# Whole expert matrices in 16 KB rows for the middle pairs of expert rounds

## The chip, the cores and the metric

The kernel runs on one core of a Trainium2 chip, in one launch. The metric is the device time of that launch in microseconds (us). Five engines of the core matter here: TensorE (PE in the profile, with its weight loads as PEld), VectorE (DVE), ScalarE (ACT), GpSimd (POOL) and SyncE (SP). SP computes nothing; it issues the transfers (DMAs) that bring weights from the chip's main memory into SBUF, the on-chip memory of 128 partitions. Sixteen DMA engines carry them out.

## What is computed

Two layers of a decoder trunk on 256 tokens of width 1024, in float32. Each layer has three attention branches, a mixture of experts and a small per-layer embedding. The change touches the mixture of experts alone: each token goes to two of 32 experts, and each expert is a gated MLP of three matrices.

```
h  = rmsnorm(x)                                   # 256 x 1024
group -> top-1 of 4, expert -> top-2 of its 8     # router
y  = (silu(xb @ w_gate_e[e]) * (xb @ w_up_e[e])) @ w_down_e[e]
x += sum over the two experts of weight * y
# w_gate_e, w_up_e: 2 x 32 x 1024 x 512;  w_down_e: 2 x 32 x 512 x 1024
```

One matrix of one expert is 2 MB. A layer has 32 x 3 of them, 201 MB, and every one is read once.

## The kernel before, in words

The program is written by hand: each engine has its own list of instructions, and semaphores order them. Each layer first runs its attention part from weights that stream through a ring of three slots; then come the expert rounds.

**Rounds and pairs.** A round takes four experts (`TILES` = 4) with room for 32 tokens each (`CAP` = 32). TensorE holds the four token blocks side by side: the tokens of expert j are 32 of the 128 columns of `xgT`, and the results stand in 32 of the 128 partitions of a PSUM bank. Two rounds make a pair, which is one turn of a loop on PE (`expert_round`, L1202, in the loop at L1251), on DVE (L2067) and on ACT. With 32 experts a layer has four pairs (`FIRST_PAIRS`), and more only if an expert has more tokens than fit.

**Chunks.** A round's weights are six chunks of 4 MB: two for gate, two for up, two for down. A chunk holds one half of the matrix of each of the four experts, and `load_expert_chunk` (L593) issues four DMAs for it, one for each expert: 128 partitions, 8 KB in each (a row of the matrix's layout is 16 KB in main memory, and a chunk takes its first or its second half). There are four chunk slots in SBUF (`expert_slot`, three in `work`, one in `ring`). SP waits until the chunk that lay in a slot four chunks ago has been used (`s_ex_used`) and then issues the next four DMAs; `s_ex` counts what has landed, 16 for each DMA. SP loads the first pair before its loop (L605 to L617) and each later pair in the loop at L618.

**TensorE in a round.** `expert_in` (L1190) waits for a chunk and issues 16 matmuls of 32 columns by 512, over four blocks k of the contraction and the four experts j, the experts innermost:

```
for k in range(4):
    for j in range(TILES):
        last = mm(ps[CAP * j:CAP * (j + 1), bank, :], xgT[:, 4 * c + k, CAP * j:CAP * (j + 1)],
                  in_slot(n)[:, j, k, :], start=(c + k == 0), stop=(c == 1 and k == 3))
```

In float32 each matmul shows as two records, so 32 for a chunk. After gate and up come the scattering of the round before (L1186), the gathering of the next round's tokens (L1180), transposes (L1221, L1225), and two chunks of down matmuls (L1236). DVE and ACT take gate and up out of PSUM (L1599, L2085, L1278).

**The plan.** How many pairs a layer has is computed on DVE from the router's result (L1974 to L1993) and written as integers to a table `tbl`. `plan` (L529) loads one of them into a register: the pairs before this layer, the number of pairs, the last pair, and the expert of each place.

Of the kernel before, what the change touches and what calls it, by code (L numbers as in the profile page):

```python
# [29 lines left out]
ALU = mybir.AluOpType  # L30
# [3 lines left out]
P = 128  # L34
# [3 lines left out]
KT = D // P  # L38
# [10 lines left out]
E = 32  # L49
# [3 lines left out]
FT = FF // P  # L53
CAP = 32
TILES = P // CAP
FIRST_PASS = E // TILES
OVERFLOW = 16
UNITS = E + OVERFLOW

CHUNKS = 12  # L60
FIRST_PAIRS = FIRST_PASS // 2
# [109 lines left out]
def _build(nc, a, ctx):  # L171
# [119 lines left out]
    def expert_slot(n):  # L291
        i = n % 4
        if i == 2:
            return ring_flat[:, 0:CHUNK_N]
        i = min(i, 2)
        return work[:, i * CHUNK_N:(i + 1) * CHUNK_N]

    def in_slot(n):
        return expert_slot(n).rearrange("p (j k n) -> p j k n", j=TILES, k=4)

# [9 lines left out]
    xgT = M.take(KT, P)  # L310
# [213 lines left out]
    s_out = signal("out_stored")  # L524


    BEFORE, PAIRS_AT, LAST = UNITS, UNITS + 1, UNITS + 2

    def plan(eng, L, at, lo, hi):  # L529


        return eng.value_load(tbl[0:1, bass.ds(L * 64 + at, 1)], min_val=lo, max_val=hi)
# [17 lines left out]
    @block.sync  # L550
    def _(sp):
        sp.dma_start(posi[:, :], a["positions"].rearrange("(t p) -> p t", p=P),
                     allow_slow_non_contiguous=True).then_inc(s_posi.sem, 16)
        sp.dma_start(x[:, :, :], a["x"].rearrange("(t p) d -> p t d", p=P)).then_inc(s_x0.sem, 16)
        sp.dma_start(tab[:, 0:FIRST_N], a["tables"][:, 0:FIRST_N]).then_inc(s_tab0.sem, 16)
        w_gate = a["w_gate_e"].rearrange("l e (p k) n -> (l e) p (k n)", k=KT)
        w_up = a["w_up_e"].rearrange("l e (p k) n -> (l e) p (k n)", k=KT)
        w_down = a["w_down_e"].rearrange("l e (p k) n -> (l e) p (k n)", k=FT)

        def one(ap, i):  # L560

            return ap[bass.ds(i, 1)]

        with sp.Fori(0, L_N) as L:

            sp.wait_ge(s_par_used.sem, s_par_used.at(L, 1))
            sp.dma_start(cols[:, :], one(a["cols"], L).rearrange("l p n -> (l p) n")).then_inc(s_par.sem, 16)
            sp.dma_start(rows[:, :], one(a["rows"], L).rearrange("l n -> (l n)").partition_broadcast(P)
                         ).then_inc(s_par.sem, 16)
            src = one(a["wa2"], L).rearrange("l k n -> (l k) n")  # L570
            sp.wait_ge(s_zero.sem, 1)
            for j in range(4):
                sp.dma_start(wa2[32 * j + 16:32 * (j + 1), :], src[0:RANK, :]).then_inc(s_par.sem, 16)
            sp.dma_start(ba_b[:, :], src[RANK:RANK + 1, :]).then_inc(s_par.sem, 16)

            def load_static(j):
                name, c0, n = STATIC[j]
                kt = slot_view(j).shape[1]
                src = one(a[name], L)[:, :, c0:c0 + n]
                if name == "w_o":  # L580
                    src = src.rearrange("l (k p) n -> p (l k) n", p=P)
                else:
                    src = src.rearrange("l (p k) n -> (l p) k n", k=kt)
                sp.dma_start(slot_view(j), src).then_inc(s_slot[j % 3].sem, 16)

            for j in range(BEFORE_MOE):

                if j != J_AQ:
                    sp.wait_ge(s_static_used.sem, chunk_used(L, j - 2 if j in (0, 1, J_BK) else -3 if j == 2 else j - 3))
                load_static(j)  # L590
            sp.dma_start(w_ple, one(a["w_ple"], L).rearrange("l (p k) n -> (l p) k n", k=2)).then_inc(s_wple.sem, 16)

            def load_expert_chunk(n, experts):  # L593

                half = n % 2
                matrix = (w_gate, w_up, w_down)[n % 6 // 2]
                place = expert_slot(n).rearrange("p (j n) -> p j n", j=TILES)
                for j in range(TILES):
                    src = one(matrix, experts[j])[:, :, half * 2048:(half + 1) * 2048].rearrange("l p n -> (l p) n")
                    sp.dma_start(place[:, j], src).then_inc(s_ex[n % 4].sem, 16)  # L600

            first = [[L * E + TILES * r + j for j in range(TILES)] for r in range(2)]

            sp.wait_ge(s_mg.sem, s_mg.at(L, 12))
            for n in (0, 1, 3):  # L605
                load_expert_chunk(n, first[0])
            sp.wait_ge(s_static_used.sem, chunk_used(L, J_WO1))
            load_expert_chunk(2, first[0])
            sp.wait_ge(s_tbl.sem, L + 1)
            base = plan(sp, L, BEFORE, 0, 4096)  # L610
            n_pairs = plan(sp, L, PAIRS_AT, FIRST_PAIRS, PAIRS_LIMIT)
            for n in range(4, CHUNKS):
                sp.wait_ge(s_ex_used.sem, CHUNKS * base + (n - 3))
                if n == CHUNKS - 1:

                    sp.wait_ge(s_units.sem, L + 1)
                load_expert_chunk(n, first[n // 6])  # L617
            with sp.Fori(0, n_pairs - 1) as g:  # L618
                prev = base + g
                for n in range(CHUNKS):  # L620
                    if n % 6 == 0:
                        experts = [L * E + plan(sp, L, 8 * g + (8 + TILES * (n // 6) + j), 0, E - 1)
                                   for j in range(TILES)]
                    sp.wait_ge(s_ex_used.sem, CHUNKS * prev + (n + CHUNKS - 3))
                    load_expert_chunk(n, experts)
            last = plan(sp, L, LAST, FIRST_PAIRS - 1, 4096)
            for j in (J_PG0, J_PG1):
                sp.wait_ge(s_ex_used.sem, CHUNKS * last + CHUNKS - 1)
                load_static(j)
        for t in range(T):  # L630

            sp.wait_ge(s_pg.sem, 4 * L_N + 2 * t + 2)
            sp.dma_start(a["out"].rearrange("(t p) d -> p t d", p=P)[:, t, :], x[:, t, :]).then_inc(s_out.sem, 16)
        sp.wait_ge(s_out.sem, 16 * T)
# [37 lines left out]
    def _(pe):  # L672
# [7 lines left out]
        with pe.Fori(0, L_N) as L:  # L680
# [506 lines left out]
                              start=False, stop=False, skip_group_check=True)  # L1187
                return last

            def expert_in(pp, r, up):  # L1190

                bank = 6 + up
                for c in range(2):
                    n = 6 * r + 2 * up + c
                    pe.wait_ge(s_ex[n % 4].sem, 192 * pp + 64 * (n // 4 + 1))
                    for k in range(4):
                        for j in range(TILES):
                            last = mm(ps[CAP * j:CAP * (j + 1), bank, :], xgT[:, 4 * c + k, CAP * j:CAP * (j + 1)],  # L1198
                                      in_slot(n)[:, j, k, :], start=(c + k == 0), stop=(c == 1 and k == 3))
                    last.then_inc(s_ex_used.sem, 1)  # L1200

            def expert_round(pp, gg, r):  # L1202

                pe.wait_ge(s_xg.sem, gg + L + (r + 1))
                pe.wait_ge(s_swT.sem, gg + (r + 1))
                expert_in(pp, r, 0)

                pe.wait_ge(s_hg.sem, gg + (r + 1))
                expert_in(pp, r, 1)

                pe.wait_ge(s_ye.sem, gg + (r + 1))
                scatter_tile(0)
# [17 lines left out]
                for c in range(2):  # L1230
                    n = 6 * r + 4 + c
                    pe.wait_ge(s_ex[n % 4].sem, 192 * pp + 64 * (n // 4 + 1))
                    for k in range(2):
                        for f in range(2):
                            for j in range(TILES):
                                last = mm(ps[CAP * j:CAP * (j + 1), 4 + f, :],  # L1236
                                          hgT[:, 2 * c + k, CAP * j:CAP * (j + 1)],
                                          down_slot(n)[:, j, k, f * 512:(f + 1) * 512],
                                          start=(c + k == 0), stop=(c == 1 and k == 1))
                    last.then_inc(s_ex_used.sem, 1)  # L1240
# [7 lines left out]
            base = plan(pe, L, BEFORE, 0, 4096)  # L1248
            last_pair = plan(pe, L, LAST, FIRST_PAIRS - 1, 4096)
            n_pairs = plan(pe, L, PAIRS_AT, FIRST_PAIRS, PAIRS_LIMIT)  # L1250
            with pe.Fori(0, n_pairs) as g:  # L1251
                pp = base + g
                for r in range(2):
                    expert_round(pp, 2 * pp, r)

            pe.wait_ge(s_ye.sem, 2 * last_pair + 3)
            for t in range(T):
# [267 lines left out]
    def _(dve):  # L1525
# [47 lines left out]
        for L in range(L_N):  # L1573
# [390 lines left out]
            def select(dst, at):  # L1964
# [20 lines left out]
            v.tensor_reduce(over_pairs, pair_at, AX.X, ALU.add)  # L1985
            dve.drain()
            ts(row_f[:, PAIRS_AT:PAIRS_AT + 1], over_pairs, float(FIRST_PAIRS), None, ALU.add)
            stt(out=row_f[:, LAST:LAST + 1], in0=over_pairs, scalar=float(FIRST_PAIRS - 1), in1=base_f[:, :], op0=ALU.add,
                op1=ALU.add)
            dve.drain()  # L1990
            v.tensor_copy(tbl[0:1, bass.ds(L * 64 + BEFORE, 3)], row_f[0:1, BEFORE:BEFORE + 3])
            ts(base_f[:, :], row_f[:, LAST:LAST + 1], 1.0, None, ALU.add)
            dve.drain().then_inc(s_tbl.sem, 1)  # L1993

# [150 lines left out]
```

## Time and profile before

| what | us |
|---|---|
| median of three runs (1791.57 to 1802.73) | 1802.03 |
| the profiled execution, its own time | 1792.59 |
| its span, from the first to the last instruction | 1790.7 |

The profile comes from one execution. The span is what the views add up to; the 1.9 us beside it are launch and end. The views name engines as above; "L1198" is line 1198 of the kernel. An arrow `work<-in_w_gate_e` is a destination and its source.

### The profile page before, as it was taken

What the parts mean: (1) busy time and instruction counts of PE and PEld (TensorE: products, weight loads), DVE (VectorE), ACT (ScalarE), POOL (GpSimd) and SP (SyncE); (2) the same over time, 40 slices, a digit from 0 to 9 for tenths busy, and PEclk for the clock granted to TensorE, in tenths of its full rate; (3) what the DMA queues carried; (4) which work ended last, traced back from release to release, by engine and by line L of the source; (5) the groups of instructions that cost most, each with busy time, mean ns of one, the idle gap of its engine ahead of it and who ended that gap; (6) DMA issues with size and microseconds to landing.
All of it is one profiled execution on the core that took longest, in us unless ns stands there. A gap on an engine that the chain in (4) does not pass through costs nothing.

```text
span 1790.7 us, 19469 instructions
## 1 busy us (share of the span) xinstructions
PE 1442.9 (81%) x7852; PEld 836.0 (47%) x7853; DVE 395.4 (22%) x755; ACT 223.9 (13%) x423; POOL 37.6 (2%) x36
## 2 busy tenths in 40 slices
PE   7999999997757665667899999999976566666668
PEld 6667888853212221222385677887522122212223
DVE  3442514134000000000244325141330000000002
ACT  1221312111000000000212222111200000000002
POOL 0011000000000000000000210000000000000000
PEclk9999999999787787887999999999998788878879
DMA  7332033397999999999452420334889999999992
GB/s 254 119 141 94 1 141 141 101 400 320 420 421 421 421 421 421 421 421 421 174 189 95 141 94 11 137 136 139 363 367 420 420 421 421 421 421 420 421 405 103
DMA packets 98640, 502.44 MB, mean 281 GB/s; under 512 B 7778, under 2 KB 10340, under 8 KB 48148
## 3 DMA queue, kind: packets, MB, share of 16 engines
q1 hardware_dynamic: 98068, 498.79, 69.4%
q0 software_dynamic: 512, 2.81, 0.4%
q8 instruction: 42, 0.69, 0.2%
q14 instruction: 18, 0.15, 0.0%
HBM read 500.53 MB, written 1.05 MB: 280 GB/s over the span
## 4 chain that ended last, share of the span: by engine, by line
PE 55%; DMA 32%; SPq 10%; DVE 1%; issue 1%; ACT 1%; DVEq 0%; ACTq 0%
PE ps L697 12%; DMA work<-in_w_gate_e 10%; DMA work<-in_w_down_e 10%; DMA work<-in_w_up_e 10%; PE ps L1015 9%; SPq L600 9%; PE ps L1198 6%; PE ps L1034 5%; PE ps L718 5%; PE ps L1120 3%; PE ps L1236 2%; PE ps L853 1%; PE ps L865 1%; PE ps L1153 1%; PE ps L1186 1%
## 5 line engine op out<-in xcount | busy, mean ns | idle before, releaser
L1198 PE MATMUL ps<-work 128*32 128x512 f32 x1536 | 261.9, 845 | 185.1 <-DMA work<-in_w_gate_e 92.7
L1278 ACT ACTIVATE work<-ps 128x512 f32<-128x512 f32 (+3 forms) x208 | 109.5, 552 | 1144.6 <-PE ps L1221 398.8
L1198 PEld LDWEIGHTS ps<-work 128*32 128x32 f32 x1536 | 60.0, 147 | 384.2 <-issue 162.7
L697 PE MATMUL ps<-ring,hT 128*128 128x512 f32 (+2 forms) x576 | 220.7, 540 | 3.9 <-DVE hT L1592 3.9
L1015 PE MATMUL ps<-hT,ring 128*128 128x256 f32 x768 | 169.1, 380 | 0.0
L1599 DVE SCALAR_TENSOR_TENSOR work<-work,ps 128x512 f32<-128x512 f32 (+1 forms) x44 | 32.3, 735 | 571.9 <-ACT work L1278 571.9
L697 PEld LDWEIGHTS ps<-ring,hT 128*128 128x128 f32 x576 | 105.6, 196 | 106.4 <-issue 102.6
L1015 PEld LDWEIGHTS ps<-hT,ring 128*128 128x128 f32 x768 | 145.3, 190 | 20.9 <-issue 1.4
L1198 PE MATMUL ps<-ring,work 128*32 128x512 f32 x512 | 87.9, 850 | 73.7 <-DMA ring<-in_w_gate_e 45.8
L1236 PE MATMUL ps<-work 128*32 128x512 f32 x768 | 99.2, 663 | 35.7 <-DMA work<-in_w_down_e 28.9
L1198 PEld LDWEIGHTS ps<-ring,work 128*32 128x32 f32 x512 | 23.5, 149 | 137.8 <-issue 137.8
L1034 PE MATMUL ps<-work,ring 128*128 128x256 f32 x384 | 85.1, 380 | 2.9 <-ACT work L1278 2.9
L718 PE MATMUL ps<-hT,ring 128*128 128x256 f32 x384 | 83.7, 380 | 2.0 <-DMA ring<-in_w_in 1.0
L1034 PEld LDWEIGHTS ps<-work,ring 128*128 128x128 f32 x384 | 72.6, 190 | 13.2 <-issue 3.5
L718 PEld LDWEIGHTS ps<-hT,ring 128*128 128x128 f32 x384 | 72.6, 190 | 12.2 <-DMA ring<-in_w_in 1.2
L1236 PEld LDWEIGHTS ps<-work 128*32 128x32 f32 x768 | 24.9, 119 | 103.8 <-issue 60.4
L1180 PEld LDWEIGHTS ps<-work,h 128*128 128x128 f32 x576 | 67.1, 192 | 8.6 <-issue 8.1
L1186 PE MATMUL ps<-hT,work 128*128 128x512 f32 x144 | 66.6, 605 | 2.3 <-ACT hT L1278 2.3
L2085 DVE SCALAR_TENSOR_TENSOR work<-work,ps 128x512 f32<-128x512 f32 x16 | 11.0, 687 | 258.3 <-PE ps L1198 258.0
L1180 PE MATMUL ps<-work,h 128*128 128x128 f32 x576 | 67.2, 275 | 0.0
L1120 PE MATMUL ps<-ring,work 128*128 128x512 f32 x128 | 55.7, 594 | 2.1 <-issue 2.1
L1186 PEld LDWEIGHTS ps<-hT,work 128*128 128x128 f32 x144 | 25.9, 189 | 44.7 <-issue 40.6
(270 smaller groups left out, 1069.4 us busy)
## 6 DMA issues: line engine op xcount, KB each, us to landing
work<-in_w_gate_e SPq DMA_DIRECT2D x96, 1024.0 KB, 26.3
work<-in_w_up_e SPq DMA_DIRECT2D x96, 1024.0 KB, 26.9
work<-in_w_down_e SPq DMA_DIRECT2D x96, 1024.0 KB, 26.7
ring<-in_w_in SPq DMA_DIRECT2D x26, 2048.0 KB, 8.1
ring<-in_w_up_e SPq DMA_DIRECT2D x32, 1024.0 KB, 25.5
ring<-in_w_gate_e SPq DMA_DIRECT2D x32, 1024.0 KB, 25.1
ring<-in_w_down_e SPq DMA_DIRECT2D x32, 1024.0 KB, 27.2
ring<-in_w_o SPq DMA_DIRECT2D x4, 2048.0 KB, 7.7
```

Of the source, the lines that this page charges most:

```text
L600: sp.dma_start(place[:, j], src).then_inc(s_ex[n % 4].sem, 16)
L697: last = mm(ps[:, bank, at:at + n], hT[:, k, t * P:(t + 1) * P], w[:, k, c0:c0 + n], start=(k == 0), stop=(k == w.shape[1] - 1))
L718: last = mm(ps[:, b, (m % 2) * SEQ:(m % 2 + 1) * SEQ], w[:, k, m * P:(m + 1) * P], hT[:, k, :], start=(k == 0), stop=(k == KT - 1))
L1015: last = mm(ps[:, i, b * SEQ:(b + 1) * SEQ], w[:, k, c0:c0 + P], hT[:, k, :], start=(k == 0), stop=(k == KT - 1))
L1034: last = mm(ps[:, 2 + i, b * SEQ:(b + 1) * SEQ], w[:, k, c0:c0 + P], yT[:, k, :], start=(k == 0), stop=(k == 3))
L1120: last = mm(ps[:, bank, :], mergedT[:, k, t * P:(t + 1) * P], w[:, k, :], start=(k == 0), stop=(k == KT - 1))
L1180: last = mm(ps[:, 4 + k // 4, (k % 4) * P:(k % 4 + 1) * P], h_block(t, k), sel[:, t].rearrange("p j s -> p (j s)"), start=(t == 0), stop=( ...
L1186: last = mm(ps[:, 2 * t + f, :], selwT[:, t * P:(t + 1) * P], ye[:, f * 512:(f + 1) * 512], start=False, stop=False, skip_group_check=True)
L1198: last = mm(ps[CAP * j:CAP * (j + 1), bank, :], xgT[:, 4 * c + k, CAP * j:CAP * (j + 1)], in_slot(n)[:, j, k, :], start=(c + k == 0), stop ...
L1236: last = mm(ps[CAP * j:CAP * (j + 1), 4 + f, :], hgT[:, 2 * c + k, CAP * j:CAP * (j + 1)], down_slot(n)[:, j, k, f * 512:(f + 1) * 512], s ...
L1278: return nc.scalar.activation(*args, **kw)
L1599: return stt(out=out, in0=half_tanh, scalar=1.0, in1=gated, op0=ALU.add, op1=ALU.mult)
```

## The change

The pairs between the first and the last take another kind of chunk. It holds the whole matrix of two experts instead of half of the matrix of four: chunk c of gate, up or down has experts 2c and 2c+1. `load_whole_chunk` issues four DMAs for it as well, two for each expert: one for partitions 0 to 63, one for partitions 64 to 127, each with 16 KB in a partition. On PE `expert_in` and the down part get a branch `whole`: all eight blocks k (for down: both halves f and all four k) for two experts, again 16 matmuls a chunk. The pairs' loops on SP and PE are split into first pair, loop, last pair, and DVE writes one more integer to the table, the pair before the last.

```
+            def load_whole_chunk(n, experts):
+
+                matrix = (w_gate, w_up, w_down)[n % 6 // 2]
+                place = expert_slot(n).rearrange("p (j n) -> p j n", j=TILES // 2)
+                for j in range(TILES // 2):
+                    for rows_ in (slice(0, P // 2), slice(P // 2, P)):
+                        src = one(matrix, experts[2 * (n % 2) + j])[:, rows_, :].rearrange("l p n -> (l p) n")
+                        sp.dma_start(place[rows_, j], src).then_inc(s_ex[n % 4].sem, 16)
...
-            with sp.Fori(0, n_pairs - 1) as g:
+            with sp.Fori(0, n_pairs - 2) as g:
                 prev = base + g
...
                     sp.wait_ge(s_ex_used.sem, CHUNKS * prev + (n + CHUNKS - 3))
-                    load_expert_chunk(n, experts)
+                    load_whole_chunk(n, experts)
+            prev = plan(sp, L, NEXT_TO_LAST, FIRST_PAIRS - 2, 4096)
+            for n in range(CHUNKS):
...
+                sp.wait_ge(s_ex_used.sem, CHUNKS * prev + (n + CHUNKS - 3))
+                load_expert_chunk(n, experts)
...
-                    for k in range(4):
-                        for j in range(TILES):
+                    for k in range(KT if whole else 4):
+                        for j in range(TILES // 2 if whole else TILES):
+                            if whole:
+                                at = CAP * (2 * c + j)
+                                last = mm(ps[at:at + CAP, bank, :], xgT[:, k, at:at + CAP], whole_slot(n, KT)[:, j, k, :],
+                                          start=(k == 0), stop=(k == KT - 1))
+                                continue
...
+                    if whole:
+                        for f, k in [(f, k) for f in range(2) for k in range(FT)]:
+                            for j in range(TILES // 2):
+                                at = CAP * (2 * c + j)
+                                last = mm(ps[at:at + CAP, 4 + f, :], hgT[:, k, at:at + CAP],
+                                          whole_slot(n, FT)[:, j, k, f * 512:(f + 1) * 512],
+                                          start=(k == 0), stop=(k == FT - 1))
+                        last.then_inc(s_ex_used.sem, 1)
+                        continue
...
-            with pe.Fori(0, n_pairs) as g:
-                pp = base + g
+            for r in range(2):
+                expert_round(base, 2 * base, r, False)
+            with pe.Fori(0, n_pairs - 2) as g:
+                pp = base + g + 1
                 for r in range(2):
-                    expert_round(pp, 2 * pp, r)
+                    expert_round(pp, 2 * pp, r, True)
+            for r in range(2):
+                expert_round(last_pair, 2 * last_pair, r, False)
...
-            stt(out=row_f[:, LAST:LAST + 1], in0=over_pairs, scalar=float(FIRST_PAIRS - 1), in1=base_f[:, :], op0=ALU.add,
-                op1=ALU.add)
+            for at, less in ((LAST, 1), (NEXT_TO_LAST, 2)):
+                stt(out=row_f[:, at:at + 1], in0=over_pairs, scalar=float(FIRST_PAIRS - less), in1=base_f[:, :],
+                    op0=ALU.add, op1=ALU.add)
```

On SP, in the loop over the pairs after the first, the DMAs of up and down stood like this before (`work` and `ring` are the slots; 128x2048 is partitions by floats, so 8 KB in each of 128):

```order
L600 DMA ring<-in_w_up_e 128x2048 [waits expert_chunk_used]
L600 DMA ring<-in_w_up_e 128x2048 x3
L624 REGISTER_ALU
L600 DMA work<-in_w_up_e 128x2048 [waits expert_chunk_used]
L600 DMA work<-in_w_up_e 128x2048 x3
L624 REGISTER_ALU
L600 DMA work<-in_w_down_e 128x2048 [waits expert_chunk_used]
L600 DMA work<-in_w_down_e 128x2048 x3
```

At the same place, in the loop over the middle pairs, there now stand:

```order
L612 DMA ring<-in_w_up_e 64x4096 [waits expert_chunk_used]
L612 DMA ring<-in_w_up_e 64x4096 x3
L636 REGISTER_ALU
L612 DMA work<-in_w_up_e 64x4096 [waits expert_chunk_used]
L612 DMA work<-in_w_up_e 64x4096 x3
L636 REGISTER_ALU
L612 DMA work<-in_w_down_e 64x4096 [waits expert_chunk_used]
L612 DMA work<-in_w_down_e 64x4096 x3
```

The number of DMAs, their size of 1 MB, their waits and their order are the same; each reaches 64 partitions instead of 128.

On PE the end of the code for one pair was this before, the down part of its second round:

```order
L1229 REGISTER_ALU [waits act_taken]
L1236 MATMUL ps<-ring,work 32x512 [waits expert_slot2_loaded,gathered_taken]
L1236 MATMUL ps<-ring,work 32x512 x15
L1236 MATMUL ps<-work 32x512 [waits expert_slot3_loaded]
L1236 MATMUL ps<-work 32x512 x15
L1251 REGISTER_ALU
L1251 COMPARE_AND_BRANCH
```

Now the first pair ends there, and the loop over the middle pairs begins with code of its own for gate:

```order
L1269 MATMUL ps<-work 32x512 [waits expert_slot3_loaded]
L1269 MATMUL ps<-work 32x512 x15
L1286 UNCONDITIONAL_BRANCH
L1286 ISA
L1229 REGISTER_ALU [waits gathered_taken]
L1214 ISA [waits weighted_selection_taken]
L1219 MATMUL ps<-work 32x512 [waits expert_slot0_loaded]
L1219 MATMUL ps<-work 32x512 x15
```

The waits and the count of 16 matmuls a chunk stay; L1219 goes over two experts and eight k where L1198 goes over four experts and four k.

## Rows read from the trace of the kernel before

**Rows 1.** The page: the span in 40 slices (part 2)
```profile
PE   7999999997757665667899999999976566666668
...
PEclk9999999999787787887999999999998788878879
DMA  7332033397999999999452420334889999999992
GB/s 254 119 141 94 1 141 141 101 400 320 420 421 421 421 421 421 421 421 421 174 189 95 141 94 11 137 136 139 363 367 420 420 421 421 421 421 420 421 405 103
```

**Rows 2.** The page: the chain that ended last, by engine (part 4)
```profile
PE 55%; DMA 32%; SPq 10%; DVE 1%; issue 1%; ACT 1%; DVEq 0%; ACTq 0%
```

**Rows 3.** Busy time by stretch, with granted clock, DMA share and GB/s, expert rounds
```profile
core 0: us, PE busy (x) PEld busy (x) DVE busy (x) ACT busy (x) POOL busy (x), PEclk, DMA share, GB/s
...
540.00:600.00 60.00, 40.92 (x242) 13.48 (x235) 3.99 (x9) 2.60 (x4) 0.00 (x0) 0.75 1.01 421
600.00:660.00 60.00, 37.72 (x250) 13.32 (x242) 3.99 (x9) 2.60 (x4) 0.00 (x0) 0.85 1.01 421
...
1420.00:1480.00 60.00, 39.55 (x246) 13.34 (x242) 3.99 (x9) 2.60 (x4) 0.00 (x0) 0.80 1.01 421
```

**Rows 4.** What PE waited for: us in total, times, longest us
```profile
PE ps L1198 <- DMA work<-in_w_gate_e: 92.7, 20, 6.3
PE ps L1198 <- DMA work<-in_w_up_e: 88.4, 22, 5.0
```

**Rows 5.** The page: expert DMAs by issue, count, size, us to landing (part 6)
```profile
work<-in_w_gate_e SPq DMA_DIRECT2D x96, 1024.0 KB, 26.3
...
ring<-in_w_up_e SPq DMA_DIRECT2D x32, 1024.0 KB, 25.5
```

**Rows 6.** Timeline of a middle round, layer one: start us, us, engine, line
```profile
555.60 5.34 PE L1236 MATMUL ps<-work 128*32 128x512 f32 x32 [2.29 <-DMA work<-in_w_down_e]
...
575.50 6.21 PE L1198 MATMUL ps<-work 128*32 128x512 f32 x32 [3.85 <-DMA work<-in_w_gate_e]
...
585.46 6.34 PE L1198 MATMUL ps<-work 128*32 128x512 f32 x32 [3.76 <-DMA work<-in_w_up_e]
...
595.44 6.47 PE L1198 MATMUL ps<-work 128*32 128x512 f32 x32 [3.64 <-DMA work<-in_w_up_e]
...
601.84 3.70 PE L1186 MATMUL ps<-hT,work 128*128 128x512 f32 x8
...
605.38 3.73 PE L1180 MATMUL ps<-work,h 128*128 128x128 f32 x32
...
610.68 3.64 PE L1236 MATMUL ps<-ring,work 128*32 128x512 f32 x32 [0.87 <-ACT work L1278]
```

**Rows 7.** DMA packets and queue share, 480 to 780 us (8 KB rows)
```profile
DMA packets 17339, 126.25 MB, mean 421 GB/s; under 512 B 1929, under 2 KB 1929, under 8 KB 1929
...
q1 hardware_dynamic: 17337, 126.23, 101.3%
```

**Rows 8.** The same, 168.7 to 176 us: one 2 MB w_in DMA, 2 KB rows
```profile
DMA packets 1040, 2.10 MB, mean 287 GB/s; under 512 B 16, under 2 KB 16, under 8 KB 1040
...
q1 hardware_dynamic: 1040, 2.10, 82.2%
```

**Rows 9.** The same, 144 to 151 us: one 2 MB w_br_c DMA, 16 KB rows
```profile
DMA packets 144, 2.10 MB, mean 300 GB/s; under 512 B 16, under 2 KB 16, under 8 KB 16
...
q1 hardware_dynamic: 144, 2.10, 79.6%
```

**Rows 10.** The planning step on DVE (line 1988): count, duration ns min/median/max
```profile
L1988 DVE SCALAR_TENSOR_TENSOR ring<-ring,base_f x2: 148/149/150, 403.7 to 1294.4; 128x1 f32<-128x1 f32 x2
```

More of the change, by code:

```diff
@@ L296, in expert_slot, with whole_slot @@
         return work[:, i * CHUNK_N:(i + 1) * CHUNK_N]
+    def whole_slot(n, rows):
+        return expert_slot(n).rearrange("p (j k n) -> p j k n", j=TILES // 2, k=rows)
     def in_slot(n):
@@ L524, in _build @@
     s_out = signal("out_stored")
-    BEFORE, PAIRS_AT, LAST = UNITS, UNITS + 1, UNITS + 2
+    BEFORE, PAIRS_AT, LAST, NEXT_TO_LAST = UNITS, UNITS + 1, UNITS + 2, UNITS + 3
     def plan(eng, L, at, lo, hi):
@@ L624, in _ @@
                     sp.wait_ge(s_ex_used.sem, CHUNKS * prev + (n + CHUNKS - 3))
-                    load_expert_chunk(n, experts)
+                    load_whole_chunk(n, experts)
+            prev = plan(sp, L, NEXT_TO_LAST, FIRST_PAIRS - 2, 4096)
+            for n in range(CHUNKS):
+                if n % 6 == 0:
+                    experts = [L * E + plan(sp, L, 8 * n_pairs + (TILES * (n // 6) + j - 8), 0, E - 1)
+                               for j in range(TILES)]
+                sp.wait_ge(s_ex_used.sem, CHUNKS * prev + (n + CHUNKS - 3))
+                load_expert_chunk(n, experts)
             last = plan(sp, L, LAST, FIRST_PAIRS - 1, 4096)
@@ L1188, in scatter_tile, with expert_in @@
                 return last
-            def expert_in(pp, r, up):
+            def expert_in(pp, r, up, whole):
                 bank = 6 + up
@@ L1200, in expert_in, with expert_round @@
                     last.then_inc(s_ex_used.sem, 1)
-            def expert_round(pp, gg, r):
+            def expert_round(pp, gg, r, whole):
                 pe.wait_ge(s_xg.sem, gg + L + (r + 1))
                 pe.wait_ge(s_swT.sem, gg + (r + 1))
-                expert_in(pp, r, 0)
+                expert_in(pp, r, 0, whole)
                 pe.wait_ge(s_hg.sem, gg + (r + 1))
-                expert_in(pp, r, 1)
+                expert_in(pp, r, 1, whole)
                 pe.wait_ge(s_ye.sem, gg + (r + 1))
@@ L1987, in _ @@
             ts(row_f[:, PAIRS_AT:PAIRS_AT + 1], over_pairs, float(FIRST_PAIRS), None, ALU.add)
-            stt(out=row_f[:, LAST:LAST + 1], in0=over_pairs, scalar=float(FIRST_PAIRS - 1), in1=base_f[:, :], op0=ALU.add,
-                op1=ALU.add)
+            for at, less in ((LAST, 1), (NEXT_TO_LAST, 2)):
+                stt(out=row_f[:, at:at + 1], in0=over_pairs, scalar=float(FIRST_PAIRS - less), in1=base_f[:, :],
+                    op0=ALU.add, op1=ALU.add)
             dve.drain()
-            v.tensor_copy(tbl[0:1, bass.ds(L * 64 + BEFORE, 3)], row_f[0:1, BEFORE:BEFORE + 3])
+            v.tensor_copy(tbl[0:1, bass.ds(L * 64 + BEFORE, 4)], row_f[0:1, BEFORE:BEFORE + 4])
             ts(base_f[:, :], row_f[:, LAST:LAST + 1], 1.0, None, ALU.add)
```

## Prediction

> **What bounds the kernel now.** I read the page's slices first. Between slices 10 and 19, and again from 31 on, the DMA engines are busy in nine tenths or more of the time and move 420 or 421 GB/s, whatever TensorE does beside them [rows 1]. These are the expert rounds of the two layers. The chain that ended last gives DMA 32% of the span [rows 2]. The table of stretches says the same more sharply: DMA share 1.01 and 421 GB/s in every 60 us, while TensorE is busy for 38 to 41 of the 60 [rows 3]. TensorE waits for gate and up chunks 42 times in one slot group alone, up to 6.3 us each [rows 4]. In the timeline one chunk begins every 9.96 us (575.50, 585.46, 595.44) [rows 6], and 4 x 1024 KB at 421 GB/s is 9.96 us too. So in this stage the time is the bytes divided by the DMA rate. TensorE has a reserve, and SP issues long ahead: an expert DMA lands 26 us after its issue, more than two chunks later [rows 5].
>
> **How much is changed.** The page has 96 + 96 + 96 DMAs into `work` and 3 x 32 into `ring`, each 1 MB [rows 5]: 384, so 96 chunks, 8 pairs, 4 in each layer. The first and last pair keep their form; two pairs in each layer change: 4 x 12 = 48 chunks, which now take 48 x 9.96 = 478 us. Whatever the change does to the DMA rate acts on these 478 us.
>
> **Packets.** A row goes out as one packet. For 8 KB: 101.3% of 16 engines over 300 us is 4862 us, by 17339 - 1929 = 15410 packets 315.5 ns each [rows 7]. For 2 KB: 82.2% x 16 x 7.3 = 96.0 us by 1024 packets, 93.8 ns each, the start of a lone DMA included [rows 8]. The line through both has a slope of 36.95 ns for a KB, which makes 611 ns for 16 KB, against 631 for two of 8 KB: 3.1% less, -14.9 us on 478. The other bound is the row that has 16 KB packets: 79.6% x 16 x 7 = 89.2 us by 128, 696 ns each, 10% more, +49 us [rows 9]. But it too holds the start of a lone DMA; against the 96.0 us of the 2 KB rows, on equal terms, it is 7% better. I stay near the line and take -10 us, if nothing else changes.
>
> **Where the packets go.** This is the term that decides. Now each DMA reaches all 128 partitions, 128 packets, 8 on each of 16 engines. Afterwards each reaches 64 partitions, and SP issues the lower and the upper half one behind the other. Every transfer of size in the trace goes to 128 partitions, so no row shows what 16 engines do when they write to half of them. The bounds are these. If the 421 GB/s are set by the engines or by main memory, a chunk stays at 9.96 us. If they are set by the way into the partitions, 16 engines share half of it, the rate falls to half of 421, and a chunk takes 19.9 us, twice 9.96. A little less is possible, because two engines that take turns on one way hide the gap between each other's packets: 16 KB at 36.95 ns a KB is 591 ns, two engines 1182, four packets each make 4.73 us for a DMA and 18.9 us for a chunk. Three things make me take the shared way. The rate is a flat 420 to 421 whatever matrix, slot or layer is loaded [rows 1, 3], as a fixed path of transfer gives it. I assume, though no row tells it, that an engine works its queue in order: then the second half's DMA can't use the free half before the engine has finished its share of the first, and all are in the same half at nearly the same time. And an engine that gets ahead soon waits: SP issues only about 26 us ahead [rows 5], and a new DMA then starts on all engines at once, in step again. I take 19.2 us, between 18.9 and 19.9: 48 x (19.2 - 9.96) = +443 us.
>
> The Trainium skill has a rule that speaks against this change: its page "SBUF — State Buffer", section "Door 1: The DMA port swizzle", says that partitions 0 to 63 reach only 8 of the 16 ports that DMA has into SBUF, and gives 196 GB/s measured for 1 MiB against 328 for all 128. By these two figures a chunk would take 16.7 us, an estimate, and the kernel about 2115 us. The page "DMA: Bandwidth & Descriptors", section "Rules for kernel authors", adds that two transfers to disjoint halves go one behind the other. No run here shows either yet.
>
> **TensorE.** A chunk keeps 16 matmuls, 32 records. Now four experts' columns run side by side, in eight steps: at full clock a down chunk takes 3.64 us [rows 6]. With two experts it is 16 steps: about twice, 7.1 us at full clock and 14.2 at half. At 19.2 us a chunk even half clock is hidden: 6 x 14.2 + 8.5 (scatter 3.70, gather 3.73 and transposes about 1) = 94 us in a round of 115. If the DMA keeps its rate, a round is 59.8 us and TensorE needs 6 x 7.1 + 8.5 = 51 at full clock; that cover is thin, and it is a rival below.
>
> **The rest.** DVE gets one more step of 149 ns in each layer before SP and PE read the plan [rows 10]: with its drain about 0.4 us for both layers, between 0 and 1. SP's new register loads stand before DMAs that land 26 us after issue: nothing. PE's code is three bodies instead of one: at most 1 us at each new one, of which a wait for a chunk hides most; nothing. Taken together +0.4. What is late next is still DMA: nothing new stands behind these waits that is not already behind a chunk.
>
> **Sum.** Against the profiled execution's own 1792.59 us (span 1790.7): +443 + 0.4 = 2236 us. That execution lies at the low end of the runs (1791.57 to 1802.73, median 1802.03), so for a median I say 2240 us.
>
> **Rivals.**
> *Engines out of step.* Two engines on one way need not be in the same half at the same time. If one leads by half a DMA's share, half of the conflict goes: a chunk of about 15 us, +242, 2035 us; between 1830 and 2130 for other leads. For it: nothing in the rows forbids a lead. Against it: the slowest pair of engines sets the pace, and those that lead run dry and start in step.
> *No sharing, so not slower.* The limit is in the engines; halves cost nothing, and the longer packets give 10 us: 1783 us, 1778 at best by the line. For it: a flat rate is as well explained by 16 engines at 26 GB/s each. Its point: the DMA rate in the middle pairs stays at or above 421 GB/s. Below 1784, over 1% from the median, it hardly gets, as -14.9 is the bound.
> *TensorE becomes the bound.* DMA keeps its rate, but TensorE loses its clock. A chunk after a wait of 2.29 us took 5.34 instead of 3.64 us, and those after 3.6 to 3.9 us up to 6.47 [rows 6]; the granted clock is 0.75 to 0.85 in these stretches [rows 3]. Adding up to 2.8 us to 7.1 makes 9.9 for gate and up, and a round 4 x 9.9 + 8.5 + 14.2 = 62.3 instead of 59.8: +2.5 in each of 8 rounds, +20, 1813 us. Against it: a TensorE that no longer waits keeps its clock.
> *The rows stay 8 KB*, cut again into packets: then only the halves' effect remains; it moves the first sum by 10 us and no sign.
>
> **How the numbers follow.** 1% is about what a measurement of this kernel can tell from no change. I give the shared way 0.62, with a range of its own from 2130 (17.0 us a chunk) to 2285 (19.9 us, plus the 10 us by which runs differ); engines out of step 0.13; no sharing 0.17; TensorE as the bound 0.08. The rows themselves don't decide between the first and the third; the in-step argument does. Below 1790 lies most of the third case; the other three hold 0.83, so the range is 1790 to 2285. Slower by over 1% (above 1820): 0.62 + 0.13 + a quarter of 0.08 and a little for the start-up bound of 696 ns, 0.78. Faster by over 1%: 0.02. Within 1%: 0.20.
>
> **What would show it.** Right: in the stretches of the middle pairs the DMA rate falls from 421 to about 215 to 220 GB/s with the share still near 1; packets there last about 1.2 us; TensorE's waits for chunks grow from under 6 to about 10 us; the first and the last pair of each layer keep 421. Wrong: 421 GB/s or more in the middle pairs, or TensorE without waits before gate chunks.

## The result and the profile after

The changed kernel takes 2254.49 us (median of 4 runs, 2235.5 to 2262.19), the kernel before 1800.53 us beside it (4 runs). The ratio is 1.2513, with a 95% interval of 1.2455 to 1.257. The profiled execution has a time of 2235.5 us and a span of 2233.7. It is the lowest of its four; that of before, with 1792.59 us, lies near the low end of its runs too. The spans differ by 443.0 us, the medians by 454.0.

The page's slices of the changed kernel, which answer to [rows 1]:

```profile
PE   7999999864655464546889999998545455645668
...
DMA  6421327899999999999654213278999999999994
GB/s 224 144 83 39 117 109 275 333 408 220 218 219 220 220 219 220 220 371 420 235 190 151 76 38 125 105 281 334 403 224 222 222 227 222 225 225 225 412 420 160
```

The row to look at is the last. Before, 420 and 421 stood in nearly all slices of the expert rounds. Now 218 to 220 stand in eight slices of the first layer and 222 to 227 in eight of the second, between slices of 371 to 420 that belong mostly to the first and the last pair. The row DMA above it shows nothing of this: nine tenths or more, as before. The share counts the time that packets took, however slowly they moved.

The table of stretches, which answers to [rows 3] (columns as there):

```profile
440.00:480.00 40.00, 20.76 (x132) 4.82 (x128) 0.69 (x1) 1.62 (x2) 0.00 (x0) 0.83 1.01 420
...
600.00:660.00 60.00, 30.10 (x104) 7.14 (x102) 0.00 (x0) 1.02 (x1) 0.00 (x0) 0.70 1.01 220
660.00:720.00 60.00, 37.57 (x162) 13.19 (x160) 3.99 (x9) 1.58 (x3) 0.00 (x0) 0.81 1.01 219
...
1020.00:1080.00 60.00, 39.08 (x234) 13.32 (x230) 2.67 (x4) 2.60 (x4) 0.00 (x0) 0.77 1.01 419
```

The DMA share is 1.01 in every row, at 420 GB/s in the first pair (440 to 480 us), at 220 in the middle pairs and at 419 in the last (1020 to 1080). TensorE is busy for 30 and 38 of 60 us in the two rows of the middle pairs; for most of the rest it waits for weights, as the timeline below shows.

The DMA view of the changed kernel from 560 to 740 us, inside the middle pairs, answers to [rows 7]:

```profile
DMA packets 3013, 39.51 MB, mean 220 GB/s; under 512 B 601, under 2 KB 601, under 8 KB 601
...
q1 hardware_dynamic: 3009, 39.46, 100.9%
```

100.9% of 16 engines over 180 us is 2906 us; divided by the 3013 - 601 = 2412 packets of 16 KB that is 1205 ns for one. The rows before give 315.5 ns for 8 KB, 631 for two of them [rows 7]. So the same bytes take 1.91 times as long.

The timeline of the middle pair answers to [rows 6]:

```profile
561.15 9.71 PE L1219 MATMUL ps<-ring,work 128*32 128x512 f32 x32 [10.05 <-DMA ring<-in_w_up_e]
...
580.28 8.69 PE L1219 MATMUL ps<-work 128*32 128x512 f32 x32 [9.41 <-DMA work<-in_w_up_e]
...
599.47 8.76 PE L1261 MATMUL ps<-work 128*32 128x512 f32 x32 [2.60 <-DMA work<-in_w_down_e]
...
618.66 9.97 PE L1261 MATMUL ps<-work 128*32 128x512 f32 x32 [10.43 <-DMA work<-in_w_down_e]
```

In the first layer a chunk begins every 19.13 to 19.19 us, where it was 9.96. TensorE's own part of it, 8.7 to 10.0 us, is about half, and it waits for about 10 us before a chunk (2.60 in the third row, where the scattering, the gathering and the transposes stand in between). The second layer is a little faster. These rows are the first and the last of its 24 changed chunks, so 23 chunks take 430.73 us, 18.73 each:

```profile
1638.46 8.67 PE L1219 MATMUL ps<-work 128*32 128x512 f32 x32 [12.49 <-DMA work<-in_w_gate_e]
...
2069.19 10.04 PE L1261 MATMUL ps<-work 128*32 128x512 f32 x32 [11.01 <-DMA work<-in_w_down_e]
```

What SP waited for looks alarming at first:

```profile
SPq L612 <- PE ps L1219: 445.3, 28, 19.1
...
SPq L612 <- PE ps L1261: 195.4, 12, 19.1
```

SP spends 641 us waiting for TensorE to free a slot. But the DMA share is 1.01 in the stretches above, so the queues do not run empty there: SP waits because it is far ahead, not because TensorE is late. Of two engines that wait for each other, the view that decides is that of the resource which never pauses.

### The profile page after: what moved, and what is told of

It reads as the page before. It is cut to its first block, busy times and chain, and to the rows that moved or that the text cites. A ratio compares the mean times of both kernels' runs of the same rounds, so it can differ in the third digit from the quotient of the medians.

```text
span 2233.7 us, 19465 instructions
## 1 busy us (share of the span) xinstructions
PE 1622.4 (73%) x7852; PEld 883.5 (40%) x7853; DVE 395.9 (18%) x757; ACT 223.9 (10%) x423; POOL 37.6 (2%) x36
## 4 chain that ended last, share of the span: by engine, by line
PE 62%; another core or an unknown queue 18%; DMA 14%; SPq 4%; DVE 1%; issue 1%; ACT 1%; DVEq 0%; ACTq 0%
PE ps L1219 13%; PE ps L716 10%; DMA work<-in_w_gate_e 8%; PE ps L1034 7%; PE ps L1261 6%; PE ps L737 4%; PE ps L1053 4%; SPq L603 3%; PE ps L1222 3%; PE ps L1139 2%; DMA work<-in_w_down_e 2%; DMA work<-in_w_up_e 2%; PE ps L1205 2%; PE ps L1199 2%; PE ps L872 1%
## 5 line engine op out<-in xcount | busy, mean ns | idle before, releaser
L1219 PE MATMUL ps<-work 128*32 128x512 f32 x768 | 219.7, 737 | 243.2 <-DMA work<-in_w_gate_e 125.8
L1219 PEld LDWEIGHTS ps<-work 128*32 128x32 f32 x768 | 49.9, 132 | 413.1 <-issue 148.1
L1261 PE MATMUL ps<-work 128*32 128x512 f32 x384 | 106.3, 717 | 100.1 <-DMA work<-in_w_down_e 100.1
L1222 PE MATMUL ps<-work 128*32 128x512 f32 x768 | 116.3, 761 | 78.5 <-DMA work<-in_w_up_e 45.6
L1219 PE MATMUL ps<-ring,work 128*32 128x512 f32 x256 | 72.3, 728 | 76.8 <-DMA ring<-in_w_up_e 39.4
L1261 PEld LDWEIGHTS ps<-work 128*32 128x32 f32 x384 | 24.6, 129 | 178.9 <-DMA work<-in_w_down_e 108.1
L1222 PEld LDWEIGHTS ps<-work 128*32 128x32 f32 x768 | 28.8, 135 | 163.9 <-issue 71.4
L1219 PEld LDWEIGHTS ps<-ring,work 128*32 128x32 f32 x256 | 18.9, 131 | 130.2 <-issue 130.2
L1269 PE MATMUL ps<-work 128*32 128x512 f32 x384 | 51.8, 688 | 24.1 <-DMA work<-in_w_down_e 20.6
```

Of the source, the lines that this page charges most:

```text
L1219: last = mm(ps[at:at + CAP, bank, :], xgT[:, k, at:at + CAP], whole_slot(n, KT)[:, j, k, :], start=(k == 0), stop=(k == KT - 1))
L1261: last = mm(ps[at:at + CAP, 4 + f, :], hgT[:, k, at:at + CAP], whole_slot(n, FT)[:, j, k, f * 512:(f + 1) * 512], start=(k == 0), stop=(k ...
L1269: last = mm(ps[CAP * j:CAP * (j + 1), 4 + f, :], hgT[:, 2 * c + k, CAP * j:CAP * (j + 1)], down_slot(n)[:, j, k, f * 512:(f + 1) * 512], s ...
```

## The experiments

The edits separate what the change mixes: which partitions a DMA reaches, how long its rows are, whether a chunk holds whole matrices, and how TensorE goes over it. The comparisons are with the kernel before on the same chip: 1797.84 us for the first four (29 runs), 1798.26 us for the others (23 runs).

**e1: all 128 partitions, the rest as changed.** Each matrix comes in one DMA of 2 MB.

```
-                    for rows_ in (slice(0, P // 2), slice(P // 2, P)):
-                        src = one(matrix, experts[2 * (n % 2) + j])[:, rows_, :].rearrange("l p n -> (l p) n")
-                        sp.dma_start(place[rows_, j], src).then_inc(s_ex[n % 4].sem, 16)
+                    src = one(matrix, experts[2 * (n % 2) + j]).rearrange("l p n -> (l p) n")
+                    sp.dma_start(place[:, j], src).then_inc(s_ex[n % 4].sem, 32)
```

> The chunks of the changed kernel (two whole matrices, 16 KB rows), but each matrix comes in one DMA of 2 MB to all 128 partitions instead of two of 1 MB to 64. Theory (the way into half of the partitions is shared): the middle pairs go back to 421 GB/s or a little more, up to 430 by the line through the packet rows, and the time to 1778 to 1800 us. Rival (16 KB packets, or reading whole matrices from main memory, are slow): the rate stays near 220 GB/s, 2235 to 2260 us. Second rival (TensorE with two columns becomes the bound): full DMA rate but gaps in it, about 1813 us.

Measured: 1790.29 us (12 runs), ratio to before 0.9968, interval 0.9954 to 0.9983. All of the loss is gone, and a little more. e1 also has half as many DMAs, each twice as large; e4 below keeps their count and size. The DMA view from 520 to 700 us:

```profile
DMA packets 5283, 76.90 MB, mean 427 GB/s; under 512 B 589, under 2 KB 589, under 8 KB 589
q1 hardware_dynamic: 5278, 76.83, 100.4%
```

A 16 KB packet takes 100.4% x 16 x 180 / (5283 - 589) = 616 ns here. So neither 16 KB rows nor reading whole matrices is slow; both rivals on that fall with this run.

**e2: whole matrices with the DMAs of before.** Each matrix comes in two DMAs of 128 partitions and 8 KB rows. What is left of the change is TensorE's way over the chunk.

```
-                    for rows_ in (slice(0, P // 2), slice(P // 2, P)):
-                        src = one(matrix, experts[2 * (n % 2) + j])[:, rows_, :].rearrange("l p n -> (l p) n")
-                        sp.dma_start(place[rows_, j], src).then_inc(s_ex[n % 4].sem, 16)
+                    for at in (0, 2048):
+                        src = one(matrix, experts[2 * (n % 2) + j])[:, :, at:at + 2048].rearrange("l p n -> (l p) n")
+                        sp.dma_start(place[:, j, at:at + 2048], src).then_inc(s_ex[n % 4].sem, 16)
```

> Two whole matrices in a chunk, loaded by four DMAs of 1 MB to all 128 partitions with 8 KB rows: the DMAs of the kernel before, the matmuls of the changed one. Theory: 421 GB/s in the middle pairs and the time of the kernel before within 0.5%, 1790 to 1805 us, chunks of matmuls of 7 to 10 us hidden behind chunks of 9.96 us. Rival (TensorE becomes the bound): 1805 to 1820 us, DMA share under 1 in the middle pairs. Rival (reading whole matrices is slow): near 2250 us.

Measured: 1799.7 us (10 runs), ratio 1.0011, interval 0.9992 to 1.003. Two rows of the table of stretches:

```profile
600.00:660.00 60.00, 50.30 (x240) 17.40 (x240) 3.99 (x9) 2.60 (x4) 0.00 (x0) 0.97 1.01 421
660.00:720.00 60.00, 53.17 (x242) 17.50 (x240) 3.99 (x9) 2.60 (x4) 0.00 (x0) 0.91 1.01 421
```

TensorE is busy for 50 to 53 of 60 us instead of 38 to 41 [rows 3], the DMA rate stays 421, and the time does not move: the two-column matmuls are hidden. The granted clock is 0.91 to 0.97 here against 0.75 and 0.85 in [rows 3], beside a TensorE that waits less.

**e3: only the halves.** Chunks and matmuls as before the change, 8 KB rows, but in the middle pairs a DMA goes to 64 partitions of two neighbouring experts.

```
...
+                for j in range(0, TILES, 2):
+                    for rows_ in (slice(0, P // 2), slice(P // 2, P)):
+                        src = matrix[bass.ds(experts[j], 2)][:, rows_, half * 2048:(half + 1) * 2048].rearrange("l p n -> p l n")
+                        sp.dma_start(place[rows_, j:j + 2], src).then_inc(s_ex[n % 4].sem, 16)
...
-                    expert_round(pp, 2 * pp, r, True)
+                    expert_round(pp, 2 * pp, r, False)
```

> Chunks and matmuls of the kernel before (half matrices of four experts, 8 KB rows), but in the middle pairs each DMA of 1 MB goes to 64 partitions of two experts, lower half and upper half in turn. Theory: 215 to 225 GB/s in the middle pairs, a chunk of 8 KB packets of twice 313 ns, 2220 to 2280 us. Rivals (16 KB packets, whole matrices, or two-column matmuls are the cause): 421 GB/s, 1785 to 1805 us.

Measured: 2251.76 us, one run. The DMA view from 520 to 700 us:

```profile
DMA packets 5328, 38.83 MB, mean 216 GB/s; under 512 B 591, under 2 KB 591, under 8 KB 591
q1 hardware_dynamic: 5324, 38.78, 101.9%
```

101.9% x 16 x 180 / (5328 - 591) = 620 ns for a packet of 8 KB, against 315.5 [rows 7]. The halves alone make the whole loss, with short rows and the old matmuls. e1 and e3 together show from both sides that the halves are the cause.

**e4: 64 partitions, but every second one.** The changed kernel's DMAs of 64 rows of 16 KB go to the even, then to the odd partitions.

```
-                    for rows_ in (slice(0, P // 2), slice(P // 2, P)):
-                        src = one(matrix, experts[2 * (n % 2) + j])[:, rows_, :].rearrange("l p n -> (l p) n")
-                        sp.dma_start(place[rows_, j], src).then_inc(s_ex[n % 4].sem, 16)
+                    for odd in range(2):
+                        src = one(matrix, experts[2 * (n % 2) + j])[:, odd:P:2, :].rearrange("l p n -> (l p) n")
+                        sp.dma_start(place[odd:P:2, j], src).then_inc(s_ex[n % 4].sem, 16)
```

> The changed kernel with its DMAs of 64 rows of 16 KB, but to the even and to the odd partitions instead of to the lower and to the upper half. Theory (it is the half of the partitions, not the number 64, that is shared): 380 to 430 GB/s in the middle pairs, 1780 to 1850 us. Rival (any DMA to 64 partitions runs at half rate, or 16 KB rows do): near 220 GB/s, 2235 to 2265 us.

Measured: 1791.56 us (10 runs), ratio 0.9967, interval 0.9951 to 0.9983. The table of stretches has in the middle pair:

```profile
600.00:660.00 60.00, 52.31 (x242) 17.85 (x240) 3.99 (x9) 2.60 (x4) 0.00 (x0) 0.93 1.01 427
```

The number of 64 is not the cause. Which 64 it is decides: 427 GB/s with every second partition, 220 with a block of 64.

**e5: quarters.** DMAs of 1 MB to 32 partitions, 16 KB of each of two experts.

```
...
+                for q in range(4):
+                    rows_ = slice(32 * q, 32 * (q + 1))
+                    src = matrix[bass.ds(experts[2 * (n % 2)], 2)][:, rows_, :].rearrange("l p n -> p l n")
+                    sp.dma_start(place[rows_], src).then_inc(s_ex[n % 4].sem, 16)
```

> The changed kernel with DMAs of 1 MB to 32 partitions (a quarter) of both experts, 16 KB rows, four quarters in turn. Which partitions share a way is the question. If a lower quarter reaches the same ways as the lower half (8 of 16): still near 220 GB/s in the middle pairs, 2235 to 2265 us. If the rate goes with the number of partitions: about 110 GB/s, a chunk of 38 us, near 3150 us. If what counts is that neighbouring DMAs differ: faster than 220 GB/s.

Measured: 2283.59 us, one run. In its table of stretches:

```profile
600.00:660.00 60.00, 27.75 (x98) 6.64 (x96) 0.00 (x0) 1.02 (x1) 0.00 (x0) 0.73 1.01 211
```

211 GB/s, not 110: a block of 32 partitions reaches nearly as much as a block of 64. So the rate does not go with the number of partitions. The time lies 19 us above the 2265 that this case gave at most. That partitions 0 to 31 and 32 to 63 share the same ways is the reading that fits; the run takes all four quarters in turn and does not show it of any two.

**e6: both halves in flight.** SP issues the lower halves, GpSimd the upper ones on its own queue, with semaphores of their own for which TensorE waits too.

```
...
+                    pool.wait_ge(s_ex_used.sem, CHUNKS * (FIRST_PAIRS * L + g) + (n + CHUNKS - 3))
+                    for j in range(TILES // 2):
+                        e = L * E + 8 * (g + 1) + TILES * (n // 6) + 2 * (n % 2) + j
+                        src = matrices[n % 6 // 2][e:e + 1, P // 2:P, :].rearrange("l p n -> (l p) n")
+                        pool.dma_start(place[P // 2:P, j], src).then_inc(s_upper[n % 4].sem, 16)
...
```

> The changed kernel, but the lower halves are issued by SP and the upper halves by GpSimd on its own queue, each with its own semaphores, so that both halves are in flight at the same time. Theory (halves cost because all engines are in the same half at the same time): engines that serve two queues mix the halves, the rate in the middle pairs rises above 220 GB/s, between 300 and 427, 1790 to 2050 us. Rival (a DMA to half of the partitions is slow whatever runs beside it, or the engines stay in step over two queues): near 220 GB/s, 2235 to 2270 us. Against both: GpSimd writes its descriptors itself, which may add waits of its own.

Measured: 2124.09 us, one run. The DMA view from 600 to 700 us:

```profile
DMA packets 2012, 26.40 MB, mean 264 GB/s; under 512 B 400, under 2 KB 400, under 8 KB 400
q1 hardware_dynamic: 1007, 13.22, 51.1%
q0 software_dynamic: 1002, 13.14, 49.7%
```

Half of the bytes go over each queue, and the rate is 264 GB/s: above 220, as the theory wanted, but short of the 300 it gave as the least, and the time is 74 us above its 2050. Two queues with a half each help by a fifth and do not repair the change. The two shares add up to 100.8%, so by them the engines always have a packet under way, and waits of GpSimd are not what is missing. 16 KB take 100.8% x 16 x 100 / (2012 - 400) = 1000 ns, between the 616 of e1 and the 1205 of the changed kernel. Whether the engines are still partly in step, this run does not tell.

**e8 and e9: more of e1.** e8 loads whole matrices also in the second round of the first pair and the first round of the last; e9 is e1 again beside it. What e8 adds to e1:

```
-                load_expert_chunk(n, first[n // 6])
+                (load_expert_chunk if n < 6 else load_whole_chunk)(n, first[n // 6])
...
-                load_expert_chunk(n, experts)
+                (load_whole_chunk if n < 6 else load_expert_chunk)(n, experts)
...
-                expert_round(base, 2 * base, r, False)
+                expert_round(base, 2 * base, r, r == 1)
...
-                expert_round(last_pair, 2 * last_pair, r, False)
+                expert_round(last_pair, 2 * last_pair, r, r == 0)
```

> As e1 (whole matrices, 2 MB DMAs to all 128 partitions), but also in the second round of the first pair and the first round of the last pair: 24 more chunks of 9.82 instead of 9.96 us. Theory (time is bytes by DMA rate): 3.4 us less than e1, ratio to before about 0.995. Rival (TensorE's two-column matmuls come out of hiding at the start or the end): no gain over e1 or a loss of some us.

> The same kernel as e1, beside e8 on the same chip: ratio to before 0.9968 within its interval, about 0.2% above e8 by the theory.

Measured: e8 1789.81 us (12 runs), ratio 0.9962, interval 0.9946 to 0.9977; e9 1789.58 us (12 runs), ratio 0.9957, interval 0.994 to 0.9973. The 3.4 us are not there. Locally the rate did rise: from 440 to 480 us e8 has the first row below, e9 the second.

```profile
440.00:480.00 40.00, 30.42 (x120) 7.67 (x122) 0.69 (x1) 0.78 (x2) 0.00 (x0) 0.87 1.01 427
```

```profile
440.00:480.00 40.00, 20.80 (x132) 4.83 (x128) 0.69 (x1) 1.62 (x2) 0.00 (x0) 0.79 1.01 420
```

But the intervals are wider than the gain, and the profiled spans are equal, 1786.2 us. Where the rest stayed is not settled. e1 and e4 are faster than the changed kernel by all of its loss and than the kernel before by 0.3 to 0.4% (the intervals of e1, e4 and e9 all end below 1); e8 adds nothing to e1 that can be measured.

## Why the prediction was right, by its steps

**What bounds the stage.** The time was put down to bytes by DMA rate in the expert rounds, and 48 chunks were said to change. Both hold: the rate falls only in the middle pairs, and the four signs named beforehand all came (about 220 GB/s at a full share, packets of 1.2 us, waits of about 10 us, 419 and 420 GB/s in the last and the first pair). That 48 x (19.2 - 9.96) = +443 us is to the microsecond what the spans differ by is in part luck. By the timeline it is 24 x (19.17 - 9.96) + 24 x (18.73 - 9.96) = +432 us. The other 11 are not of these chunks: the first expert matmul alone starts 5.7 us later (414.0 us instead of 408.3), and two profiles of one kernel, e1 and e9, differ by 3.7 us there (410.4 and 414.1). By the medians the loss is 454, and the median of 2254 is 14 us over the forecast of 2240. The profiled run is the lowest of four that spread over 27 us; where the slower ones lose more is not shown. The stated range, 1790 to 2285, took in three of the four cases and so tests little; the rate and the packets decide between them. Two slips in the working change no sum: the terms of the upper end add up to about 2280 and not 2285, and the slices at the edges of the expert rounds have 320, 405 and 103 GB/s, not 420.

**The deciding term.** The prediction took two engines to share one way into the partitions, with their gaps hidden, 18.9 to 19.9 us for a chunk, and chose 19.2. The first layer has 19.13 to 19.19; the second, with 18.73, lies a little below the 18.9 that the prediction had as the least. e3 shows that the halves alone make the loss, e1 and e4 that it goes when the blocks go, and e5 that a block of 32 already reaches as much as a block of 64. No view shows the ways themselves: that two engines share one is the reading that fits packets of 1205 ns against 616.

One rival was neither named nor tried. Every slow version also reads its rows from main memory as a block of 64 or 32 neighbours, since row and partition go together in all these DMAs, and no run parts the two. Against it speaks the load of `x` in the kernel before: 1 MB that lies in one piece in main memory, to all 128 partitions, in rows of 4 KB. The DMA view of the kernel before from 3 to 5.2 us, with packets of 4 KB alone, those of `x`:

```profile
DMA packets 192, 0.79 MB, mean 357 GB/s; under 512 B 0, under 2 KB 0, under 8 KB 192
q1 hardware_dynamic: 192, 0.79, 90.9%
```

90.9% x 16 x 2.2 / 192 is 167 ns for a packet, where the prediction's line through 2 KB and 8 KB gives 168. So a block of neighbouring rows was not slow to read there; for rows of 8 and 16 KB it is not shown.

The Trainium skill, "SBUF — State Buffer", section "Door 1: The DMA port swizzle", says that a block of 64 has as few ports as one of 32. The runs agree in kind: here these give 220 and 211 GB/s. The two figures of the Trainium skill for 1 MiB, 196 and 328 GB/s, would have made 16.7 us for a chunk and about 2115 us, an estimate. The runs have 220 and 421 in a stream of many DMAs, so the ratio is nearer to two, and the measurement decides. The same table of the Trainium skill has about 218 GB/s as what the partitions 0 to 63 come to in large transfers, which the prediction did not use. The first layer's 218 to 220 lie there, the second layer's 222 to 227 above it.

**In step.** By its own words the in-step argument was what decided between the shared way and no sharing, and it is the weakest part. That engines work a queue in order and are in the same half at nearly the same time was assumed. The rates agree with it, 218 to 220 GB/s in the first layer and half of 421 being 210.5, and the alternative, a chunk of about 15 us, did not come. But the reason given, that an engine that gets ahead soon runs dry and starts again in step, finds no support: the DMA share is 1.01 in the stretches of the middle pairs, and from 560 to 740 us a DMA lands about 59 us after its issue, three chunks later, so there is work queued for an engine that leads. What keeps the engines together, as far as they are, is open. A small lead may be what gives 222 to 227 in the second layer; that wasn't tried. e6, with a half on each of two queues, reaches 264.

**Packets.** The line through 2 KB and 8 KB packets gave 611 ns for 16 KB; e1 has 616. The term taken was -10 us; 48 x (9.96 - 4 x 1.049 MB / 427 GB/s) = 48 x 0.14 is about -6.7, and the ratio 0.9968 of 1797.84 us is -5.8. It has the right sign and two thirds of the size. The upper bound of 696 ns, from a lone DMA, is 80 ns above what a packet takes in a stream.

**TensorE.** Twice 3.64 us for a chunk of two columns was right: 7.06 us in e1, as the row shows, with a granted clock of 1.00 from 566.6 to 573.6 us.

```profile
566.57 7.06 PE L1218 MATMUL ps<-ring,work 128*32 128x512 f32 x32 [1.58 <-DMA ring<-in_w_gate_e]
```

The rival that it becomes the bound at +20 us fell with e2, which is at 1.0011 with all of it. What the prediction set against the rival is seen too: the wait before a chunk shrinks (to 1.58 us in this row, from 3.64 to 3.85 in [rows 6]), and the granted clock is 0.91 to 1.00 in the middle pairs of e1's first layer where it was 0.75 to 0.85.

**The rest.** The extra step on DVE and the new loads on SP were put at +0.4 us. Nothing in e2's ratio contradicts that, and nothing could show it.

## What to carry to other kernels

A DMA's share of busy time says that its engines are occupied, not that they move bytes at their rate; read GB/s and the time of a packet beside it. When a large transfer is cut along the partitions, cut it so that each piece is still spread over all of their range, for instance to every second partition, and not into blocks: here (e4 and the changed kernel) that was 427 against 220 GB/s for the same bytes, rows and count of DMAs. And a gain of one or two per cent in a packet's time is worth only its share of the stage in which the queue is never empty, here 0.3 to 0.4% of the whole.

## What the runs showed of the hardware

Sixty-four partitions taken as every second one run at the full 427 GB/s, as was expected, so that a DMA need not name all 128. Three sizes were not foreseen. A block of 32 is 4% slower than a block of 64 (211 against 220, one run). The same halves in turn ran at 218 to 220 GB/s in one layer and 222 to 227 in the other. And two queues with one half each reach 264 GB/s, a fifth more than one queue with both halves in turn, but short of the 300 that was the least expected (one run).
